# ScalarE's function tables loaded ahead of their first use, in a hybrid decoder layer on eight cores

**Trace summary.** One profiled execution on the slowest core, in us unless ns is written; L12 is line 12 of the kernel. 1 busy time (PEld: TensorE's weight loads), 2 busy tenths in 40 slices (PEclk: granted clock), 3 DMA queues, 4 the chain that ended last, 5 costly groups with the idle time before them and its releaser, 6 DMA issues.

```text
span 571.9 us, 13398 instructions; the slowest of 8 cores (561.4 to 571.9 us)
## 1 busy us (share of the span) xinstructions
PE 523.2 (91%) x5096; PEld 351.3 (61%) x5096; DVE 276.0 (48%) x564; ACT 282.8 (49%) x515; POOL 259.4 (45%) x269
## 2 busy tenths in 40 slices
PE   1587999899799799999999999999999999999983
PEld 1356566677645567667584857676665748576751
DVE  2463466443331645546464646455554736364531
ACT  2453344463533265655556464656565465645430
POOL 3396043341355353455545453634454463635342
PEclk9988999999799799999999999999999999999987
DMA  8799999997023532332322213223232232312100
GB/s 171 155 164 175 186 183 186 170 166 105 32 79 47 167 57 57 102 56 85 74 85 64 66 51 100 56 60 100 56 101 58 85 75 82 40 49 55 32 17 37
DMA packets 43440, 52.71 MB, mean 92 GB/s; under 512 B 32481, under 2 KB 32609, under 8 KB 43378
## 3 DMA queue, kind: packets, MB, share of 16 engines
q1 hardware_dynamic: 38914, 35.05, 23.7%
q0 software_dynamic: 4464, 16.81, 18.8%
HBM read 52.67 MB, written 8.39 MB: 107 GB/s over the span
## 4 chain that ended last, share of the span: by engine, by line
PE 81%; DVE 5%; DMA 4%; issue 4%; POOL 3%; ACT 1%; another core or an unknown queue 0%; DVEq 0%; POOLq 0%; ACTq 0%; SPq 0%
PE pb L343 27%; PE pb L332 26%; PE po L437 19%; DMA wi_v<-w_in 3%; DMA hT<-hb 2%; PE pb L386 2%; PE pb L354 1%; PE po L400 1%; PE po L403 1%; PE pb L412 1%; DVE bo L756 1%; PE pb L375 1%; PE pb L361 1%; DVE t L790 1%; DVE t L800 1%
## 5 line engine op out<-in xcount | busy, mean ns | idle before, releaser
L332 PE MATMUL pb<-wi_v,hT 128*128 128x512 bf16 x256 | 61.8, 394 | 5.1 <-DMA wi_v<-w_in 5.1
L936 POOL TENSOR_TENSOR usg<-usg,t 128x1024 f32<-128x1024 f32 x16 | 37.7, 2354 | 62.9 <-DVE t L790 62.9
L343 PE MATMUL pb<-hT,wi_ag 128*128 128x128 bf16 x1024 | 62.2, 223 | 1.6 <-DMA wi_ag<-w_in 1.6
L343 PEld LDWEIGHTS pb<-hT,wi_ag 128*128 128x128 bf16 x1024 | 60.7, 100 | 2.1 <-issue 1.8
L332 PE MATMUL pb<-wi_bg,hT 128*128 128x512 bf16 x256 | 60.1, 389 | 0.0
L343 PE MATMUL pb<-hT,wi_au 128*128 128x128 bf16 x1024 | 60.0, 219 | 0.0
L343 PEld LDWEIGHTS pb<-hT,wi_au 128*128 128x128 bf16 x1024 | 57.9, 98 | 0.2
L332 PE MATMUL pb<-wi_av,hT 128*128 128x512 bf16 x256 | 57.9, 379 | 0.0
L437 PE MATMUL po<-wreg,aoT 128*128 128x512 bf16 x208 | 50.8, 388 | 2.0 <-POOL aoT L941 1.5
L913 POOL TENSOR_TENSOR edk<-cs 128x256 f32<-128x256 f32 (+1 forms) x48 | 43.9, 944 | 18.4 <-DVE cs L719 18.4
L437 PE MATMUL po<-wreg,boT 128*128 128x512 bf16 x208 | 50.4, 386 | 0.0
(11 more groups left out here) (150 smaller groups left out, 883.9 us busy)
## 6 DMA issues: line engine op xcount, KB each, us to landing
xr<-x SPq DMA_DIRECT2D x16, 512.0 KB, 4.0
out<-xr SPq DMA_DIRECT2D x16, 512.0 KB, 3.4
xn<-x SPq DMA_DIRECT2D x12, 512.0 KB, 4.3
wreg<-w_out POOLq DMA_DIRECT2D x2, 2048.0 KB, 31.1
wreg<-x SPq DMA_DIRECT2D x4, 512.0 KB, 12.3
wi_v<-w_in POOLq DMA_DIRECT2D x2, 1024.0 KB, 15.6
wi_bg<-w_in POOLq DMA_DIRECT2D x2, 1024.0 KB, 29.9
wi_av<-w_in POOLq DMA_DIRECT2D x2, 1024.0 KB, 42.6
```

The lines of the kernel that those rows point to most:

```text
L332: ins = te.matmul(pt[:, :], lhsT=hT[:, c, :], rhs=wi[what][:, c, :], start=(c == 0), stop=(c == 7))
L343: ins = te.matmul(pt[:, j * 128:(j + 1) * 128], lhsT=wi[what][:, c, j * 128:(j + 1) * 128], rhs=hT[:, c, :], start=(c == 0), stop=(c == 7))
L936: ge.tensor_tensor(out=uT[:, :, :], in0=uT[:, :, :], in1=t1, op=ALU.mult).then_inc(s_u1, 1)
```

**Starting point.**

- time, median of 3 runs: 568.35 us (566.94 to 569.14)
- the profiled execution: 572.93 us, span of its slowest core 571.9 us
- spans of the 8 cores: 561.4 to 571.9 us
- TensorE busy: 523.2 us (91%)
- ScalarE busy: 282.8 us (49%)
- VectorE, GpSimd busy: 276.0 us (48%), 259.4 us (45%)
- the chain that ended last: TensorE 81%, VectorE 5%, DMA 4%, issue 4%, GpSimd 3%, ScalarE 1%

**Computes.**

```python
def hybrid_layer(x, pre_g, w_in, ...):                 # x: (8, 2048, 1024) float32
    h = rmsnorm(x, pre_g)
    z = h @ w_in                                        # 1024 -> 6160 columns
    a_u, a_v, a_gate, b_q, b_k, b_v, b_gate, b_lr = split(z)
    # A: spatial gating in chunks of 128 positions
    a_out = chunked_sgu(gelu(a_u), gelu(a_v), ...) * silu(a_gate)   # u * (W_s LN(v) + b)
    # B: gated linear attention, 4 heads, chunks of 64
    log_a = log_sigmoid(b_lr @ w_a2 + b_a2) / 16
    o = gla_chunked(b_q, b_k, b_v, log_a)               # exp of running sums of log_a
    b_out = rmsnorm(o, b_norm_g) * silu(b_gate)
    y = concat(a_out, b_out) @ w_out                    # 2048 -> 1024
    return x + rmsnorm(y, post_g)
```

**Patch.** A helper, table, puts one element of a constant through the next function; the operation's result goes to a column of stat that nothing reads. It stands right behind the last operation of the present table in ScalarE's program, so that the load in front of it is issued there. A semaphore orders each of these operations behind the one before it, as they all write the same element. In the loop there are three per tile: Gelu after decays_k, SiLU after copy_lr, Exp after silu_a.

```diff
+    s_tab = sem("tables")
...
     def act_program():
+        tables = [0]
+
+        def table(func):
+
+            if tables[0] > 0:
+                se.wait_ge(s_tab, tables[0])
+            tables[0] += 1
+            se.activation(out=stat[:, 38:39], in_=mhalf[:, 0:1], func=func).then_inc(s_tab, 1)
+
...
         copy_v(1, 3)
+        table(AF.Silu)
         for t in range(G):
             silu_b(t)
             square_o(t)
+        table(AF.Gelu)
         gelu_v(0)
         norm_v(0)
         gelu_u(0)
         for t in range(1, G):
             gelu_v(t)
+            table(AF.Silu)
             silu_a(t - 1)
             norm_v(t)
+            table(AF.Gelu)
             gelu_u(t)
             if t == 1:
                 square_x(G)
...
             decays_q(t)
             decays_k(t)
+            table(AF.Gelu)
             gelu_v(t)
             norm_v(t)
             square_y(t - 1)
             gelu_u(t)
             if more:
                 copy_lr(t + 1)
+            table(AF.Silu)
             silu_b(t)
             square_o(t)
             silu_a(t)
             if more:
+                table(AF.Exp)
                 log_decay(t + 1)
         square_y(ntiles - 1)
```

**Effect.** About level: a run takes 0.33% more time than it did.

| | before | after |
|---|---|---|
| median of 20 runs | 568.6 us | 570.29 us |
| ratio to before, 95% interval | | 1.0033 (1.0018 to 1.0048) |
| ScalarE busy in the profiled execution | 282.8 us | 289.7 us |
| spans of the 8 cores | 561.4 to 571.9 us | 564.4 to 569.2 us |

The change makes the kernel slower by 0.33%, about 1.9 us (0.0033 x 568.6), between 1.0 and 2.7 us by the interval. The ratios, here and in the experiments, leave out executions in which a disturbance lengthened a whole die; the medians and the numbers of runs include them.

The account below looks back on a forecast made before the run. The prediction took TensorE to bound the kernel. Added operations in the loop, +2.2 us, less 0.3 us from the first stage, gave about +1.9 us: 568.35 becomes 570.2 us, range 567.4 to 572.8 us.

Parts of the forecast that it names:

- What bounds: Whole kernel: TensorE, busy 91% of the span, sets the time; an earlier load gains only on a path ending there.
- No gain from the SiLU load: ScalarE, each tile: 2.62 us wait hides the load, but squaring the attention output waits 0.18 us anyway; 1.28 us off path.
- No gain from Gelu and Exp: ScalarE, each tile: these two loads have no idle time in front, so the change cannot move them.
- The chain: Loop from Exp of the gate to kdT and score product: no slack, two added operations cost 0.2 to 0.4 us a tile.
- The per-tile term: Loop: two added operations, with perhaps 0.1 us of slack in some tiles, cost about 0.2 us over 11 tiles, 2.2 us.
- The 0.3 us of gain in the first four tiles: First stage, first four tiles: at most some tenths of a microsecond gained for TensorE, counted as 0.3 us less.

**Why the prediction was right.**

- **The main cause.** The change put two one-element operations per tile, each costing 0.09 us, into a chain across the engines that already ended within 0.06 us of the moment at which TensorE waited for its result. The result is kdT, VectorE's last product of the keys with their decays. TensorE's program waits for it in front of the score product, although that product reads keT, which is ready 0.59 us earlier. An ordinary tile took 31.26 us after 31.16 us, and ten tiles took 1.49 us more (311.58 to 313.07). With these two operations alone taken out the kernel ran at 0.9996 of the time before; with their number doubled at 1.0066; with all early loads and operations kept and the chain cut by one VectorE step (kdT made ahead of the normalised y), at 0.9968. The clock played no part in the loop: it was granted at 2.4 GHz from tile 5 to tile 15, on all 8 cores, in all five profiles.
- **What bounds.** The prediction said that TensorE bounds the loop and that an earlier load gains only on a path that ends there. This held: with the two operations of the chain taken out and all other early loads kept, the time was 0.04% below that of the kernel before, with an interval of -0.23 to +0.15%.
- **No gain from the SiLU load.** The prediction said that hiding the 1.28 us load of SiLU brings nothing, since ScalarE waits for TensorE right behind it. The trace after shows waits of 1.58, 1.07 and 0.28 us for TensorE, where before there were 2.62 us ahead of the load and 0.18 us behind the pair.
- **No gain from Gelu and Exp.** The prediction read from the missing idle time in front of these loads that they could not start earlier. They do not: the Gelu load starts 0.02 us after the operation before it ends, before and after the change.
- **The chain.** The prediction named it: Exp of the gate, decays, Gelu of v, statistics, normalised y, kdT, score product. In an ordinary tile the timelines of before and after differ, step by step, in just two places of this chain, Exp and Gelu of v, each 0.11 us later after its load, with 0.02 us made up at the next step.
- **The size, and some luck.** The prediction expected 0.2 to 0.4 us for the two operations, took off about 0.1 us of slack in some tiles, and reckoned 0.2 us net in 11 tiles, +2.2 us, less 0.3 us gained in the first four tiles. The runs show 0.18 us added, 0.06 us of slack, 0.12 us lost in front of the score product and 0.10 us a tile in the end. The per-tile term was taken too large. It was read from tile 9 (counted from zero), one of four tiles of the loop (4, 5, 9 and the last) in which TensorE truly waited for kdT before; there the score product started 0.25 to 0.26 us after kdT's end, and 0.31 us in the other eight. Tile 9 lost 0.47 us, which the prediction did not see, and this made up part of it. The 0.3 us of gain in the first four tiles has not been shown. So the mechanism was right, but that the sum met the measured time within 0.1 us is partly luck.
- **The price of a one-element operation.** The 0.20 us that it lasts is not its price: the next operation starts 0.11 us after it. The Trainium skill says as much ("ScalarE: Activation LUTs", "What ACT_TABLE_LOAD costs"): back-to-back operations overlap by about 93 ns. The trace agrees: 203 ns less the measured 0.11 us leaves 93 ns.
- **What stays open.** The loop gives 1.49 us, less 0.11 us by which the wait in tile 5 became shorter, so about 1.4 us of the measured 1.9 us; the interval of the latter begins at 1.0 us. The two profiles differ in one more place. In the last tile's output product, which follows waits of 1.2 and 1.5 us, the granted clock fell from 2.4 to 1.2 GHz for a while on 7 of 8 cores after, and on 1 of 8 before; the product then took 8.1 to 8.8 us (10.0 us on the one core before) for 7.1 us. In these two profiles the stretch from the start of the last SiLU gate projection to the end grew by 1.5 us on the median core (27.75 to 29.22 us), as much as the loop. The clock fell there on 1 of 8 cores with the two operations taken out, on 3 with them doubled, and on 3 with all of them in place and the chain cut. One profile of each kernel cannot tell whether this goes with the operations. The granted clock that is listed for every core of every run says a little more. Over the runs behind the ratios its mean was 0.9881 for the kernel before, 0.9881 with the two operations taken out, 0.9889 with the chain cut and 0.9869 with the operations doubled. These 0.0012 less are up to 0.7 us of 567 us, an estimate, and ten tiles (2.97 us) leave about as much of the 3.7 us that the doubled operations cost. So a second, smaller share by the clock outside the loop fits the runs, but it is not shown, and why the clock fell was not tried.

**What to carry to other kernels.**

By these runs, an early table load pays only where the load has idle time in front of it and the operation behind it does not wait for something else. Where neither holds, what is left of the change is its marker operation, and if that falls into a chain with no slack, it is paid in every tile. Read the slack as the distance from the end of the producer to the start of its consumer, against that distance in a tile that truly waits: here 0.31 us against 0.25 us. A list of waits did not show the 0.12 us that TensorE waited in every ordinary tile.

**What the runs showed of the hardware.**

- A table load needs no long drain here. In the kernel before, the next operation starts 1.29 us after its load starts (342.38 to 343.67), and the load starts 0.02 us after the end of the operation before it (342.16 + 0.20 to 342.38). The Trainium skill ("ScalarE: Activation LUTs", "What ACT_TABLE_LOAD costs") gives 1283 ns for the load, which the rows show, and about 1380 ns more for a drain, which they do not; the measurement decides.
- ScalarE showed a gap of about 0.3 us that no other engine explains, at the same place of the program on all 8 cores. After the change it fell between Exp and Ln of tile 9:

```profile
331.19 0.58 ACT L557 ACTIVATE cs<-pb 128x512 f32<-128x512 f32 x1
332.16 0.63 ACT L559 ACTIVATE cs<-cs 128x512 f32<-128x512 f32 x1 [0.39 <-ACT cs L557]
```

  In an ordinary tile the two start 0.67 us apart, here 0.97 us. It came on top of a step of GpSimd (the power in the statistics of v) that is 0.29 us late in tile 9 of all five kernels, so that this tile lost 0.47 us. In the kernel before, and with the two operations doubled, Exp and Ln of tile 9 start as far apart as elsewhere (0.69 and 0.67 us); doubled, tile 9 took 31.74 us beside 31.45. So a part of the cost of added instructions depends on where such a gap falls. What causes it was not tried.
